# State-space outputs formed channel by time, with the state read-out added in PSUM and decays from repeated cumulated sums

### What is the reference?

```python
def ssd_chunked(xh, dt, a, bm, cm):
    ...
    xdt = (xh * dt[..., None]).reshape(b, nc, q, g, r, p)
    da = (dt * a).reshape(b, nc, q, g, r)
    da_cs = jnp.cumsum(da, axis=2)
    seg = da_cs[:, :, :, None] - da_cs[:, :, None, :]
    decay = jnp.exp(jnp.where(causal, seg, -jnp.inf))
    cb = jnp.einsum("bclgn,bcsgn->bclsg", cc, bc)
    y_diag = jnp.einsum("bclsgr,bcsgrp->bclgrp", cb[..., None] * decay, xdt)
    decay_to_end = jnp.exp(da_cs[:, :, -1:] - da_cs)
    chunk_states = jnp.einsum("bclgn,bclgrp->bcgrpn", bc, xdt * decay_to_end[..., None])
    ...   # entering[c] = exp(da_cs[c-1, -1]) * entering[c-1] + chunk_states[c-1]
    y_off = jnp.einsum("bclgn,bcgrpn->bclgrp", cc, entering) * jnp.exp(da_cs)[..., None]
    return (y_diag + y_off).reshape(b, s, h, p)

def ssd_branch(z, xbc, dt_raw, conv_w, conv_b, dt_bias, a_log, d_skip, norm_g, w_out):
    xbc = jax.nn.silu(causal_depthwise_conv(xbc, conv_w) + conv_b)
    ...
    y = (y + d_skip[:, None] * xh).reshape(b, s, D_INNER)
    yg = (y * jax.nn.silu(z)).reshape(b, s, N_SSM_GROUPS, D_INNER // N_SSM_GROUPS)
    yg = yg * lax.rsqrt(jnp.mean(yg * yg, axis=-1, keepdims=True) + EPS)
    return (yg.reshape(b, s, D_INNER) * norm_g) @ w_out
```

### What does the change do?

Decays: the cumulated sums are turned, stored to DRAM once, and loaded for each group as one tile repeated over the 128 partitions (16 KB a partition). VectorE subtracts the sum of the row's own time and clips at zero, and ScalarE takes the exponential, of 8 heads (1024 elements) at a time; three more exponentials of the same tile, times C, serve the read-out. Outputs: `xdt` and the states are now the stationary operands (64 columns a head, two heads in the two halves of the partitions), the decays and the scaled C the moving ones, and both products add up in one bank, channel by time. The skip term is added as the bank is read. The triangles, the sums, the transposes of `y`, and the separate scaling and adding of the read-out go. The order on each engine is new, and the loops over groups are unrolled.

```diff
+            pe.transpose(psum[3][:, 0:P], cs_sb[:], ident[:]).then_inc(sem("cs_turned"), 1)
...
+            def load_cs(g):
+                sp.dma_start(csb, cs_dram[g:g + 1].rearrange("o c h l -> o (c h) l").broadcast_to([P, TT * GH, P])).then_inc(sem("cs_loaded"), 16)
...
-                def sums(k):
-                    pe.wait_ge(sem("tri_ready"), g * 8 + k + 1)
-                    pe.matmul(pair(g, "s", k)[:], tri_gt[:], da_tri[:, k % 2].rearrange("p h l -> p (h l)"),
-                              start=True, stop=True).then_inc(sem("pair_done"), 1)
...
-                        ins = pe.transpose(bank[:, c * P:(c + 1) * P], y[:, c, j * P:(j + 1) * P], ident[:])
...
-                        pe.matmul(psum[4][:], xsT[:, 5, c * P:(c + 1) * P], state, start=True, stop=True).then_inc(sem("off_done"), 1)
...
-                        ins = pe.matmul(psum[c][:, h * HEAD:(h + 1) * HEAD], mix_m[:, (2 * c + h // 4) % 4, h % 4, :],
-                                        xdt[:, c, h * HEAD:(h + 1) * HEAD], start=True, stop=True)
+            def ssm_unit(g, u):
+                if u >= 2 and u < 8:
+                    pe.wait_ge(sem("conv_out"), 6 * g + u - 1)
+                elif u >= 8:
+                    pe.wait_ge(sem("z_ready"), 4 * g + u - 7)
+                elif g:
+                    pe.wait_ge(sem("z_ready"), 4 * g + u - 1)
+                pe.wait_ge(sem("unit_low"), SSM_UNITS * g + (SCU + u + 1))
+                products(psum[u % 2][:], ssm_units[SLOT[u]], (hH, hL))
...
+            def scan_y(g):
+                pe.wait_ge(sem("xdt_ready"), 4 * g + 4)
+                for j in range(4):
+                    if j == 3:
+                        pe.wait_ge(sem("state_ready"), 3 * g + 3)
+                    for c in range(TT):
+                        if j == 0:
+                            pe.wait_ge(sem("mix_ready"), 4 * g + c + 1)
+                            if c:
+                                pe.wait_ge(sem("c_scaled"), 3 * g + c)
+                                pe.wait_ge(sem("state_ready"), 3 * g + c)
+                        out = psum[2 + j][:, c * P:(c + 1) * P]
+                        for h in (2 * j, 2 * j + 1):
+                            ins = pe.matmul(out[64 * (h % 2):64 * (h % 2) + 64], xdt[:, c, h * HEAD:(h + 1) * HEAD], csb[:, GH * c + h, :],
+                                            start=True, stop=c == 0)
+                        if c:
+                            for h in (2 * j, 2 * j + 1):
+                                ins = pe.matmul(out[64 * (h % 2):64 * (h % 2) + 64], states[c - 1][:, h * HEAD:(h + 1) * HEAD],
+                                                c_exp[c - 1][:, h, :], start=False, stop=True)
+                    ins.then_inc(sem("y_done"), 1)
+
+            for g in range(GROUPS):
+                for u in range(5):
+                    ssm_unit(g, u)
+                if g:
+                    norm_sums(g - 1)
+                ssm_unit(g, 5)
+                ssm_unit(g, 6)
+                if g:
+                    norm_spread(g - 1)
+                turn_xs(g)
+                turn_b(g)
+                ssm_unit(g, 7)
+                ssm_unit(g, 8)
+                end_states(g)
+                ssm_unit(g, 9)
+                scan_y(g)
...
+            def decays(g):   # ScalarE
+                act.wait_ge(sem("cs_loaded"), 16 * g + 16)
+                for c in (1, 2, 3):
+                    act.activation(c_exp[c - 1], csb[:, GH * c:GH * c + GH, :], ACT.Exp).then_inc(sem("scan_exp"), 1)
+                for c in range(TT):
+                    act.wait_ge(sem("seg_ready"), 4 * g + c + 1)
+                    d = csb[:, GH * c:GH * c + GH, :]
+                    act.activation(d, d, ACT.Exp).then_inc(sem("scan_exp"), 1)
+
+            def take_conv(g, j):
+                act.wait_ge(sem("unit_used"), SSM_UNITS * g + (SCU + j + 1))
+                ssm_unit(g, 3 + j)
+                act.wait_ge(sem("conv_out"), g * 6 + j + 1)
...
+            for g in range(GROUPS):
+                for j in range(3):
+                    take_conv(g, j)
+                decays(g)
+                for j in range(3, 6):
+                    take_conv(g, j)
...
+            for g in range(GROUPS):   # VectorE
+                if g:
+                    take_y(g - 1)
+                for j in range(4):
+                    conv_tile(g, j)
+                segments(g)
+                for j in range(4, 6):
+                    conv_tile(g, j)
+                scale_c(g)
+                take_xs(g)
+                mix(g)
+                carry_states(g)
```

More of the change, by code:

```diff
@@ L72 @@
 C_NG = C_CONV + GROUPS * 6 * (TAPS + 1)
-NCOL = C_NG + D_INNER // P
+C_D = C_NG + D_INNER // P
+NCOL = C_D + D_INNER // P
 R_KVG = 0
@@ L232, in build @@
         ynT, at_local = part(0, D_INNER // P, S)
-        xsT, at = part(at_local, 6, S)
-        conv, at = part(at, 2, S)
-        xdt, at = part(at, TT, S)
[L236 to L240, removed]
+        conv, at = part(at_local, 2, S)
+        xend, at = part(at, 2, S)
+        c_exp3, at = part(at, GH, P)
+        nrm, at = part(at, 2, S)
+        assert at == at_local + 4096
+        xsT, at = part(at, 6, S)
+        xdt, at = part(at, TT, S)
+        csb, at = part(at, TT * GH, P)
         assert at <= 21504
+        c_exp = [part(12 * S, GH, P)[0], part(14 * S, GH, P)[0], c_exp3]
         sz = WD[:, 0:2048].rearrange("p (c n) -> p c n", c=TT)
-        state = WD[:, 2048:2560]
-        tmp = WD[:, 2560:3072]
+        states = [WD[:, 2048:2560], WD[:, 2560:3072], state3[:]]
         b_tok = WD[:, 3072:3584]
@@ L376, in _ @@
                 load_heads(hg)
[L377 to L381, removed]
+            def load_cs(g):
+                sp.dma_start(csb, cs_dram[g:g + 1].rearrange("o c h l -> o (c h) l").broadcast_to([P, TT * GH, P])).then_inc(sem("cs_loaded"), 16)
+            sp.wait_ge(sem("cs_stored"), 16 * TT)
+            for g in range(GROUPS):
+                for u in range(2 if g == 0 else 0, SSM_UNITS):
+                    if u == 4:
+                        if g == 0:
+                            sp.wait_ge(sem("head_done"), HEADS_N * TT)
+                        else:
+                            sp.wait_ge(sem("y_done"), 4 * g)
+                        load_cs(g)
                     sp.wait_ge(sem("unit_low"), SSM_UNITS * g + (SCU + u - 1))
@@ L608, in norm_y, with scale_y @@
                                    ALU.mult).then_inc(sem("diag_ready"), 1)
-            def scale_y(g, by):
-                pool.wait_ge(sem("pair_taken"), pair_at(g, "n", 1) + 2)
-                carry_wait(8)
+            def scale_y(g):
+                pool.wait_ge(sem("norm_taken"), 2 * g + 2)
                 for j in range(4):
[L614 to L669, removed]
@@ L672, in merge_unit @@
+                    pool.tensor_tensor(ynT[:, 4 * g + j, :], ynT[:, 4 * g + j, :], nrm[:, 0], ALU.mult).then_inc(sem("y_scaled"), 1)
             def merge_unit(U, u, place=None):
                 unit_low(U, unitL[u], unitH[u], land[u % 2 if place is None else place])
[L674 to L684, removed]
+            def end_state(g, c):
+                pool.wait_ge(sem("xdt_ready"), g * TT + c + 1)
+                if c == 2:
+                    pool.wait_ge(sem("state_done"), g * 3 + 1)
+                ex = ex_sb[:, 1, c, g * GH:(g + 1) * GH].unsqueeze(2).to_broadcast([P, GH, HEAD])
+                pool.tensor_tensor(heads(xend[:, c % 2]), heads(xdt[:, c]), ex, ALU.mult).then_inc(sem("xend_ready"), 1)
@@ new lines, in _ @@
+            ssm_unit(0, 2)
+            for g in range(GROUPS):
+                if g:
+                    gate_y(g - 1)
+                ssm_unit(g, 3)
+                if g:
+                    square_y(g - 1, 0, 1)
+                ssm_unit(g, 4)
+                if g:
+                    square_y(g - 1, 2, 3)
+                ssm_unit(g, 5, 6)
+                if g:
+                    norm_y(g - 1)
+                ssm_unit(g, 7, 8)
+                if g:
+                    scale_y(g - 1)
+                end_state(g, 0)
+                end_state(g, 1)
+                ssm_unit(g, 9)
+                end_state(g, 2)
+                if g < GROUPS - 1:
+                    ssm_unit(g + 1, 0, 1, 2)
+                else:
+                    merge_unit(MGU, 0)
+                    merge_unit(MGU + 1, 1)
@@ L685, in _ @@
+            gate_y(GROUPS - 1)
+            square_y(GROUPS - 1, 0, 1, 2, 3)
             merge_unit(MGU + 2, 2)
             merge_unit(MGU + 3, 3)
-            norm_y(GROUPS)
-            scale_y(GROUPS, conv[:, 0])
+            norm_y(GROUPS - 1)
+            scale_y(GROUPS - 1)
             with pool.Fori(1, KT) as n:
@@ L949, in scan_group, with turn_xs @@
+                pe.matmul(psum[7][:], ones[:], nrm[:, 1], start=True, stop=True).then_inc(sem("norm_done"), 1)
+            def turn_xs(g):
+                if g:
+                    pe.wait_ge(sem("y_out"), 4 * g)
```

(148 more changed lines are left out.)

255 lines of the change are left out of this document (61 added, 194 removed).

### What does the profiler show before the change?

How to read it: one execution, slowest core, us unless ns; L and a number is a source line. 1 busy time by engine, 2 the same in 40 slices (tenths; PEclk the granted TensorE clock), 3 DMA queues, 4 the chain that set the end, 5 groups by cost and what they waited for, 6 DMA issues and landing times.

```text
span 1512.8 us, 18353 instructions
## 1 busy us (share of the span) xinstructions
PE 1366.3 (90%) x6042; PEld 1030.5 (68%) x6042; DVE 719.4 (48%) x1262; ACT 597.5 (39%) x919; POOL 557.4 (37%) x385
## 2 busy tenths in 40 slices
PE   7799999998999989998879999999994699999991
PEld 4456886555777767676658888788642588888870
DVE  3647901444444354543460110410024599999984
ACT  0232222666333314323332222422002488888871
POOL 1514997000444665845785444344100100000003
PEclk9987999999999989989789999999997799999995
DMA  5110221010211112021003222334328499999944
GB/s 206 66 42 28 98 83 53 25 52 0 84 43 70 56 42 83 28 70 54 28 32 135 90 96 78 131 120 152 149 104 319 162 373 402 412 415 417 418 162 181
DMA packets 36580, 210.18 MB, mean 139 GB/s; under 512 B 3904, under 2 KB 4288, under 8 KB 30144
## 3 DMA queue, kind: packets, MB, share of 16 engines
q1 hardware_dynamic: 33088, 197.15, 34.1%
q0 software_dynamic: 3456, 12.58, 2.2%
HBM read 193.46 MB, written 16.25 MB: 139 GB/s over the span
## 4 chain that ended last, share of the span: by engine, by line
PE 57%; issue 20%; DVE 11%; POOL 7%; ACT 2%; DMA 2%; SPq 0%; DVEq 0%; POOLq 0%; ACTq 0%
PE bank L772 8%; PE bank L773 7%; PE bank L774 7%; POOL unit L509 4%; PE bank L1080 4%; PE bank L1082 4%; PE bank L1081 4%; PE bank L1034 4%; PE bank L744 3%; DVE arena L1598 2%; PE bank L1094 2%; PE bank L1096 2%; PE bank L1095 2%; DVE small L1596 2%; PE bank L983 2%
## 5 line engine op out<-in xcount | busy, mean ns | idle before, releaser
L509 POOL TENSOR_TENSOR unit<-arena,unit 128x1024 fp32r<-128x1024 f32 x56 | 140.6, 2513 | 149.1 <-ACT unit L1172 149.1
L772 PE MATMUL bank<-split_a,unit 128*128 128x512 f32 x416 | 168.8, 406 | 8.9 <-POOL unit L509 7.1
L773 PE MATMUL bank<-split_b,unit 128*128 128x512 f32 x416 | 165.4, 398 | 0.0
L774 PE MATMUL bank<-split_a,unit 128*128 128x512 f32 x416 | 165.0, 397 | 0.0
L1703 DVE MEMSET small<- 128x1 f32 x24 | 1.4, 59 | 258.1 <-PE bank L774 257.7
L1172 ACT ACTIVATE unit<-arena 128x1024 fp32r<-128x1024 f32 x56 | 59.1, 1058 | 132.5 <-PE bank L774 94.8
L703 POOL DMA_INDIRECT arena<-h_dram,token_of x16 | 18.0, 1124 | 248.5 <-PE bank L1065 209.6
L1080 PE MATMUL bank<-moe_hi,moe_hg 128*128 128x512 f32 x256 | 102.5, 400 | 4.0 <-DVE moe_hg L1862 2.0
L1082 PE MATMUL bank<-moe_w,moe_hg 128*128 128x512 f32 x256 | 100.6, 393 | 0.0
L1081 PE MATMUL bank<-moe_hi,moe_hg 128*128 128x512 f32 x256 | 100.3, 392 | 0.0
L772 PEld LDWEIGHTS bank<-split_a,unit 128*128 128x128 f32 x416 | 80.5, 194 | 28.1 <-POOL unit L509 7.0
(11 more groups left out here) (325 smaller groups left out, 3186.6 us busy)
## 6 DMA issues: line engine op xcount, KB each, us to landing
arena<-in_w_units SPq DMA_DIRECT2D x56, 512.0 KB, 3.4
WC<-in_w_ssm SPq DMA_DIRECT2D x40, 512.0 KB, 3.4
WA<-in_w_gate SPq DMA_DIRECT2D x8, 2048.0 KB, 12.9
WB<-in_w_up SPq DMA_DIRECT2D x8, 2048.0 KB, 11.1
WC<-in_w_down SPq DMA_DIRECT2D x8, 2048.0 KB, 11.1
gatedT<-in_w_gate SPq DMA_DIRECT2D x8, 2048.0 KB, 12.8
oT<-in_w_up SPq DMA_DIRECT2D x8, 2048.0 KB, 11.4
arena<-in_w_down SPq DMA_DIRECT2D x8, 2048.0 KB, 11.2
```

The costliest lines, as they stand in the source:

```text
L509: pool.tensor_tensor(low, src, high.bitcast(F32), ALU.subtract).then_inc(sem("unit_low"), 1)
L772: pe.matmul(bank, wh[:, w], high[:, k, :], start=first and k == 0, stop=False)
L773: pe.matmul(bank, wh[:, w], low[:, k, :], start=False, stop=False)
L774: ins = pe.matmul(bank, wl[:, w], high[:, k, :], start=False, stop=last and k == KT - 1)
```

### How fast was the old version?

| what | before |
|---|---|
| median of 3 runs | 1517.52 us |
| profiled execution, span | 1514.77 us, 1512.8 us |
| TensorE busy | 1366.3 us, 90% |
| VectorE, ScalarE, GpSimd busy | 719.4, 597.5, 557.4 us |
| mean granted TensorE clock | 0.944 of full speed |
| GpSimd low part of one unit (128x1024) | 2.4 to 2.5 us |
| ScalarE high part of one unit (128x1024) | 1.05 us |
| 2 MB weight load, issue to landing | 11.1 to 12.9 us |

### What was predicted before the run?

TensorE was taken to bound the four state-space groups. A net 11 to 12 us a group, some 46 in four, plus about 4 at the end made 50 us saved: 1468 us, between 1444 and 1492.

### Did it help?

The edit saved 4.6% of the run time.

The changed kernel takes 1447.45 us, the median of 4 runs (1445.82 to 1449.52), beside 1516.76 us for the kernel before (1515.72 to 1520.22, 4 runs): a ratio of 0.954 (95% interval 0.952 to 0.956), 69 us less. The profiled execution has a span of 1444.0 us, before 1512.8.

What follows compares the result with a forecast made beforehand.

Steps and rivals of the forecast that it cites:

- the transposes of y: In each state-space group: 16 transposes leave TensorE, 8 taking 0.89 us, so 1.8 us saved a group.
- The decay sums: In each state-space group: 8 products leave TensorE, two taking 1.77 us, so 7.1 us saved a group.
- The outputs: Chunk outputs and read-outs, 9.5 us a group, become 56 products, two heads side by side, at 0.13 us each: 7.2 us.
- The end of a group: Recurrence between TensorE and VectorE, 15 us at clock 0.63: states covered by unit 9 give back 4 to 6 us more.
- Unit 6: Projection unit after the decays: waits behind VectorE's segments and ScalarE's exponentials, starting 4 to 5 us late in each group.
- The forecast's own stretch: First 36.2 us of a group: six projection units and half the transposes of y, about 5.5 us a unit.
- The end, said to give 4 us: Kernel's end, after the four groups: y no longer has to be turned, about 4 us saved.
- The way to the other side: Groups: halves not overlapping, outputs 12.4 us; wait before unit 6 18 us, clock half; about 1525 us; slower had chance 0.04.

### Why was the prediction right in direction and kind, and 20 us short?

The forecast was 1468 us, from 1444 to 1492, and the kernel takes 1447.45 us: faster, in the range, near its low end.

**The main cause.** The 69 us are two gains of like size. About 33 us come from the new order, with all else that the change did beside TensorE's work: with TensorE's old work put back into the changed kernel (eight products of 128x512 and 16 transposes a group that nobody reads, and the two heads of an output pair taken apart) it took 1485.08 us, where the kernel before took 1518.13 us in the same rounds, a ratio of 0.979 (0.973 to 0.986). About 38 us, from there to 1447.45, are TensorE's removed work. In the new order TensorE no longer goes back and forth with ScalarE and VectorE through the decay sums and the chunks. With the old work in it, the last three groups took 29.0 us less than before, of which 17.2 are time no longer lost to half clock (18.9 us before, 1.7 after) and 10.3 are waits (19.6 before, 9.3 after). And without the new order the largest part of the removed work was worth nothing: with the decay sums of the old kernel cut from 512 to 32 columns it took 1517.26 us, a ratio of 1.0005 (0.998 to 1.003). The smaller parts, the outputs and the transposes of y, were not tried in the old order.

**The decay sums were said to be worth 7.1 us a group.** As work of the new kernel about right: put back there, they cost 21.6 us in four groups, 5.4 each. Of the 28 us of work, 3.6 hid in the wait before the third state product; the wait before unit 6 did not shrink. As a gain of the old kernel it was wrong, as the cut sums show. What was saved went into half clock (11.6 us more in three groups) and into TensorE's waits (26.9 us where there were 19.6). With GpSimd's triangles cut too it took 1519.98 us. With ScalarE's exponentials and VectorE's mixes cut as well it took 1510.18 us, 4.0 of them for clearing two buffers; and with VectorE's scaling and adding of the read-out left out, 1513.66 us. So none of these steps held it by its length, and what is left is their order; that follows from leaving these out, not from a run with a part of the new order in the old kernel.

**The outputs were said to fall from 9.5 to 7.2 us a group, because two heads run side by side.** Right, and a bit better: 56 products took 6.3 us, with 0.22 us for a pair. With the heads taken apart the stage took 9.7 us and the kernel 1462.27 us, 14.8 more.

**The end of a group, 15 us at a clock of 0.63, was said to give back 4 to 6 us in waits and clock.** Nearly right for its stretch: states, read-outs and outputs together went from 18.9 to 11.9 us in the third group. Of these 7.0 us, 3.2 are the outputs' work, and 3.8 are waits and clock. That unit 9 covers the recurrence is a small part of the whole: with the unit ahead of the states the kernel took 1453.92 us, 6.5 more.

**Unit 6 was said to start 4 to 5 us late.** About right: GpSimd's low part kept TensorE waiting 4.4 us in the first group and 3.5 in the others, and in the third the ten units with their waits went from 55.9 to 60.6 us.

**The term that was mis-sized** is what waits and clock come to together. The forecast let the 4 to 6 us given back at the end and the 4 to 5 us lost at unit 6 cancel, and put the group's gain at TensorE's work, 11 to 12 us. In the last three groups it was 18.4 us each. Waits and half clock together fell by 5.4 us a group there: waits from 6.5 to 5.1 us, since the old ones around the sums and transposes went as the new one at unit 6 came, and the loss to half clock from 6.3 to 2.3 (over the three groups 18.9 and 6.8 us; 6.8 is 75.5 x 0.05, and 77.1 and 75.5 x 0.02). The rest, some 13 us a group, is work, where the forecast had 11. The sums and the transposes of y had been priced by their products alone, at 7.1 and 1.8 us; with the waits behind and between them they had stood for 10.1 and 3.4 us of the third group. The forecast's own stretch shows it: it took the first 36.2 us as six units and half of the transposes, but all 16 transposes lie there, and the units fill 32.8 us of it.

The first group gained only 7.8 us, less than the 11 to 12 of the forecast, which priced all four groups alike; it has no transposes of an earlier y to lose. The end, said to give 4 us, gave 5.8. Against the 50 us of the forecast this makes about 21 us more in the last three groups, 4 less in the first and 2 more at the end: 19 us, the distance from 1468 to 1447.45 less the rounding and a median before of 1516.76.

**The way to the other side**, halves that do not overlap and an 18 us wait ahead of unit 6, did not come about in either part. Its 1525 us does not come out of its own terms either: groups that gain nothing would have left the time at about that of the kernel before.

### What carries over to other kernels?

Where TensorE goes back and forth with other engines in thin steps, its work need not be the price: here, taking work out bought waits and a lower clock in place of time. Take it out of the round trip first (here the decays come by DMA, VectorE and ScalarE while TensorE runs projections, and the outputs come in one dense stage), and then the products removed pay: 38 us here. To split such a gain, put the removed work back into the new order as products that nobody reads: what stays of the gain is that of all the rest, the order above all.

### What did the runs show of the hardware?

- Two products of 128 columns with 64-column float32 weights, to different halves of the partitions, took 0.22 us together; in the same half, one took 0.22 us.
- Less TensorE work went with a lower clock: with the decay sums of the old kernel cut from 512 to 32 columns the mean granted clock went from 0.944 to 0.937, and with work added to the new kernel it rose from 0.953 to 0.958. With TensorE's sums and GpSimd's triangles cut in the old kernel, TensorE waited in short steps for the mix and for the read-out's bank toward the end of a group, and 16 records of output products then took 3.56 us in place of 1.75. The Trainium skill's "TensorE: Matmul & The Clock Gate" puts in its section "Terms" the penalty of throttled time at about that time multiplied by the share of clock pulses held back. At half clock that is half of 3.56 us, and the trace agrees, with 1.75 us for the same products at full clock.
- The 2 MB load that repeats 16 KB over the partitions landed in 7.6 us (median of 4). Loads of 2 MB of weights in the same kernel had medians of 11.8 to 13.6 us, but they are issued near one another; their fastest landed in 7.5 us, so no gain from the repeated source is shown.
